# Two gate tiles of a convolution layer computed ahead of the last pair's banded products

### What is the reference?

```python
def conv_mixer(h, w_in, dw, dw_b, ln_g, ln_b, w_out):
    a, b, g = jnp.split(h @ w_in, 3, axis=-1)          # 1024 -> 3 x 2048
    u = a * jax.nn.sigmoid(b)
    u = lax.conv_general_dilated(                      # depthwise, width 31
        u, dw[:, None, :].astype(u.dtype), window_strides=(1,),
        padding=[(CONV_K // 2, CONV_K // 2)],
        dimension_numbers=('NWC', 'WIO', 'NWC'),
        feature_group_count=D_INNER) + dw_b
    u = jax.nn.silu(layer_norm(u, ln_g, ln_b))         # norm over the 2048 channels
    return (u * jax.nn.silu(g)) @ w_out

# every layer
hp = rms_norm(xp, norm_g[i]) * (1.0 + sc_p) + sh_p
xp = xp + gt_p * op
```

### What does the change do?

TensorE computes the gate products of channel tiles 0 and 1 behind the banded products of the seventh pair (pr 6) and ahead of those of the last. ScalarE applies their SiLU there and writes it to EG, a part of WB[0], where it stays until VectorE's product z. GpSimd loads the gate weights of tiles 0 to 3 during the seventh pair; behind the last pair it then issues the output weights 0 and 1, and goes on with gate tile 4.

```diff
+        EG = [WB[0][:, i * T:(i + 1) * T] for i in range(2)]
+        EARLY = (0, 1)
...
                     for k in range(2):
                         conv_dw(l, 2 * pr + k)
                         mod_drain(mods_after(pr, 2 + k))
+                    if pr == 6:
+                        for ct in EARLY:
+                            for bi in BI:
+                                conv_gate(l, ct, bi)
...
                 for ct, bi in GATES:
-                    t0, n = BLKS[bi]
-                    pg = claim(("g", l, ct, bi), ring=CONV)
-                    q.wait_ge(wg_in[ct % 4], ("g", l, ct))
-                    for kt in range(7):
-                        e.matmul(pg[:, :n], lhsT=gate_weights(ct)[:, kt, :], rhs=HT[:, kt, t0:t0 + n], start=(kt == 0), stop=False)
-                    e.matmul(pg[:, :n], lhsT=gate_weights(ct)[:, 7, :], rhs=HT[:, 7, t0:t0 + n], start=False, stop=True).then_inc(*pe_done.mark(("g", l, ct, bi)))
+                    if ct not in EARLY:
+                        conv_gate(l, ct, bi)
                 tail(l, lambda ft, bi: conv_o(l, ft, bi))
...
# ScalarE
                     for ct in (2 * pr, 2 * pr + 1):
                         conv_evict(l, j, ct)
+                    if pr == 6:
+                        for ct in EARLY:
+                            for bi, (t0, n) in enumerate(BLKS):
+                                q.wait_ge(u8_in[0], ("u8", l, 6))
+                                q.wait_ge(pe_done, ("g", l, ct, bi))
+                                e.activation(out=EG[ct][:, t0:t0 + n], in_=ps[banks.where[("g", l, ct, bi)]][:, :n], func=AF.Silu).then_inc(*act_done.mark(("free", ("g", l, ct, bi))))
...
-                    q.wait_ge(pe_done, ("g", l, ct, bi))
                     if i >= 2:
                         q.wait_ge(dve_done, ("z", l) + GATES[i - 2])
-                    e.activation(out=TB[2 * (i % 2)][:, :n], in_=ps[banks.where[("g", l, ct, bi)]][:, :n], func=AF.Silu).then_inc(*act_done.mark(("free", ("g", l, ct, bi))))
+                    if ct not in EARLY:
+                        q.wait_ge(pe_done, ("g", l, ct, bi))
+                        e.activation(out=TB[2 * (i % 2)][:, :n], in_=ps[banks.where[("g", l, ct, bi)]][:, :n], func=AF.Silu).then_inc(*act_done.mark(("free", ("g", l, ct, bi))))
                     q.wait_ge(dve_done, ("t1", l, ct, bi))
...
# VectorE, conv_z
-                e.tensor_tensor(out=conv_out(ct, bi), in0=by_phase(TB[2 * (i % 2) + 1], bi), in1=by_phase(TB[2 * (i % 2)], bi), op=ALU.mult).then_inc(*dve_done.mark(("z", l, ct, bi)))
+                gate = EG[ct][:, t0:t0 + n] if ct in EARLY else TB[2 * (i % 2)][:]
+                e.tensor_tensor(out=conv_out(ct, bi), in0=by_phase(TB[2 * (i % 2) + 1], bi), in1=by_phase(gate, bi), op=ALU.mult).then_inc(*dve_done.mark(("z", l, ct, bi)))
...
# GpSimd
                         if pr < 7:
                             mod_drain(mods_after(pr, k))
+                        if pr == 6:
+                            conv_wg(l, j, 2 * k)
+                            conv_wg(l, j, 2 * k + 1)
...
-                for ct in range(16):
+                conv_wo(l, j, 0)
+                conv_wo(l, j, 1)
+                for ct in range(4, 16):
                     conv_wg(l, j, ct)
                     if ct % 2 == 1:
                         conv_wo(l, j, ct // 2)
...
# ret_vg
                     q.wait_ge(u8_in[which], ("u8", l - 1, 6 + which))
+                    q.wait_ge(dve_done, ("z", l - 1, 1, 2))
```

More of the change, by code:

```diff
@@ L485, in conv_layer, with conv_gate @@
                 for ct, bi in GATES:
-                    t0, n = BLKS[bi]
-                    pg = claim(("g", l, ct, bi), ring=CONV)
-                    q.wait_ge(wg_in[ct % 4], ("g", l, ct))
-                    for kt in range(7):
-                        e.matmul(pg[:, :n], lhsT=gate_weights(ct)[:, kt, :], rhs=HT[:, kt, t0:t0 + n], start=(kt == 0), stop=False)
-                    e.matmul(pg[:, :n], lhsT=gate_weights(ct)[:, 7, :], rhs=HT[:, 7, t0:t0 + n], start=False, stop=True).then_inc(*pe_done.mark(("g", l, ct, bi)))
-                tail(l, lambda ft, bi: conv_o(l, ft, bi))
+                    if ct not in EARLY:
+                        conv_gate(l, ct, bi)
+                tail(l, lambda ft, bi: conv_o(l, ft, bi))
+            def conv_gate(l, ct, bi):
+                t0, n = BLKS[bi]
+                pg = claim(("g", l, ct, bi), ring=CONV)
+                q.wait_ge(wg_in[ct % 4], ("g", l, ct))
+                for kt in range(7):
+                    e.matmul(pg[:, :n], lhsT=gate_weights(ct)[:, kt, :], rhs=HT[:, kt, t0:t0 + n], start=(kt == 0), stop=False)
+                e.matmul(pg[:, :n], lhsT=gate_weights(ct)[:, 7, :], rhs=HT[:, 7, t0:t0 + n], start=False, stop=True).then_inc(*pe_done.mark(("g", l, ct, bi)))
             def conv_o(l, ft, bi):
```

### Where does the old version spend its time?

The page is one execution under the profiler, slowest core; times in us unless marked ns, Lnnn a source line. Parts: engine busy times, 40 slices in busy tenths (PEclk is TensorE's granted clock), DMA queues, the critical chain, the costliest instruction groups (busy, mean ns, idle before and its releaser), DMA issues.

```text
span 1633.3 us, 29558 instructions; the slowest of 8 cores (1624.9 to 1633.3 us)
## 1 busy us (share of the span) xinstructions
PE 1508.3 (92%) x9624; PEld 833.6 (51%) x9624; DVE 952.7 (58%) x1838; ACT 855.0 (52%) x1769; POOL 171.2 (10%) x287
## 2 busy tenths in 40 slices
PE   1699997999999999999878999899999999999995
PEld 0366665544544545545435666645454455454552
DVE  1444434992646675765864344379545667666686
ACT  2723335774555737456472233467554674554844
POOL 4012210110000000001301121111000000010000
PEclk9799998999999999999999999999999999999998
DMA  9778886654045562627734898645602726164243
GB/s 208 124 130 156 147 149 109 101 81 103 1 104 143 110 149 33 156 71 161 138 58 82 142 169 156 118 84 98 129 1 47 199 46 156 59 142 117 75 94 129
DMA packets 131523, 182.68 MB, mean 112 GB/s; under 512 B 11952, under 2 KB 59056, under 8 KB 131120
## 3 DMA queue, kind: packets, MB, share of 16 engines
q0 software_dynamic: 59968, 94.91, 37.3%
q1 hardware_dynamic: 71408, 85.89, 17.6%
HBM read 206.18 MB, written 47.19 MB: 155 GB/s over the span
## 4 chain that ended last, share of the span: by engine, by line
PE 72%; DVE 10%; DMA 6%; issue 5%; ACT 4%; SPq 1%; DVEq 0%; ACTq 0%; POOL 0%; POOLq 0%
PE ps L434 15%; PE ps L523 12%; PE ps L502 8%; PE ps L514 7%; PE ps L599 5%; PE ps L446 5%; PE ps L574 3%; DVE TFS L1126 3%; DMA XT<-xT 3%; PE ps L435 2%; DVE AR L1070 2%; PE ps L600 2%; PE ps L524 2%; PE ps L560 2%; PE ps L559 2%
## 5 line engine op out<-in xcount | busy, mean ns | idle before, releaser
L523 PE MATMUL ps<-WB,HT 128*128 128x512 bf16 x1120 | 267.8, 379 | 11.2 <-DVE AR L1172 7.3
L434 PE MATMUL ps<-HT,WA 128*128 128x512 bf16 (+1 forms) x1260 | 260.6, 349 | 14.3 <-ACT HT L703 8.4
L1075 DVE SCALAR_TENSOR_TENSOR XT<-ps,MOD,XT 128x512 f32<-128x512 f32 (+1 forms) x240 | 151.2, 658 | 104.6 <-PE ps L504 56.5
L434 PEld LDWEIGHTS ps<-HT,WA 128*128 128x128 bf16 x1260 | 122.5, 99 | 122.1 <-issue 22.2
L523 PEld LDWEIGHTS ps<-WB,HT 128*128 128x128 bf16 x1120 | 108.2, 98 | 143.0 <-issue 16.4
L1030 DVE TENSOR_TENSOR WB<-ps,FST 128x512 bf16<-128x512 f32 (+1 forms) x96 | 57.7, 602 | 202.7 <-ACT FST L719 199.3
L719 ACT ACTIVATE FST<-ps 128x512 f32<-128x512 f32 (+1 forms) x96 | 50.3, 525 | 223.8 <-PE ps L435 217.9
L502 PE MATMUL ps<-AR 128*128 128x512 bf16 (+1 forms) x720 | 137.6, 343 | 1.9 <-DVE TFS L1128 1.9
L490 PE MATMUL ps<-HT,WA 128*128 128x512 bf16 (+1 forms) x672 | 136.3, 343 | 3.2 <-ACT TB L790 2.1
L514 PE MATMUL ps<-HT,WA 128*128 128x512 bf16 (+1 forms) x672 | 135.5, 343 | 2.0 <-DVE AR L1172 2.0
L681 ACT ACTIVATE TB<-XT 128x512 bf16<-128x512 f32 (+1 forms) x120 | 63.8, 555 | 107.0 <-DVE XT L1075 77.5
(11 more groups left out here) (194 smaller groups left out, 2580.6 us busy)
## 6 DMA issues: line engine op xcount, KB each, us to landing
st<-FST SPq DMA_DIRECT2D x160, 256.0 KB, 2.6
WA<-cwin POOLq DMA_DIRECT2D x92, 256.0 KB, 5.5
WB<-rwvg POOLq DMA_DIRECT2D x16, 1024.0 KB, 11.5
AR<-WB SPq DMA_DIRECT2D x128, 90.0 KB, 6.4
ADA<-adaw POOLq DMA_DIRECT2D x32, 256.0 KB, 7.1
FST<-adaw POOLq DMA_DIRECT2D x32, 256.0 KB, 7.2
AR<-cwout POOLq DMA_DIRECT2D x16, 512.0 KB, 6.4
WA<-rwqk POOLq DMA_DIRECT2D x32, 256.0 KB, 6.4
```

The costliest lines, as they stand in the source:

```text
L434: e.matmul(pa[:, :n], lhsT=w[:, kt, :], rhs=HT[:, kt, t0:t0 + n], start=(kt == 0), stop=False)
L523: e.matmul(pv[:], lhsT=HT[:, kt, t * 128:(t + 1) * 128], rhs=wv[:, kt, :], start=(kt == 0), stop=False)
L1075: e.scalar_tensor_tensor(out=XT[:, ft, t0:t0 + n], in0=pbank(key)[:, :n], scalar=MODS[l][:, 16 + ft, cond_of(bi):cond_of(bi) + 1], in1=XT[ ...
```

### How long did it take before?

| what | value |
|---|---|
| time, median of 3 runs | 1638.37 us |
| span of the profiled execution (slowest core) | 1633.3 us |
| spans of the 8 cores | 1624.9 to 1633.3 us |
| TensorE busy | 1508.3 us (92%) |
| VectorE busy | 952.7 us (58%) |
| ScalarE busy | 855.0 us (52%) |
| TensorE waits for the DMA AR<-WB at L446 | 11.9 us, 2 times |
| stretch 290 to 320 us, gates of layer 0: TensorE, VectorE, ScalarE busy | 29.23, 27.24, 22.57 us |
| share of the span in the chain that ended last: TensorE, VectorE, DMA | 72%, 10%, 6% |

### Faster or slower?

The edit hardly moved the run time (+0.38%).

The changed kernel takes 1643.28 us against 1638.32 us before (medians of 6 runs each). The ratio is 1.0038, 95% interval 1.0027 to 1.0049: it compares the fast runs alone, whose means are 1643.2 and 1637.0 us, and leaves out one slow run of the kernel before, of 1902.25 us. That is 6.2 us slower; the measured time lies inside the stated range.

The account below looks back on a forecast made before the run. The prediction took VectorE to bound the gate stage, so TensorE time saved there brings nothing. Early gates 0.7, table load 1.4 and weight loads 1.6 us sum to 3.7 us slower: 1642.1 us, range 1636.5 to 1646.5.

Parts of the forecast that it names:

- The gates against the hole: Ahead of the last pair: six early gate blocks, 8.7 us, fill holes costing 9.3 and 7.4 us; 0.7 us lost in all.
- The table load: Gate stage's first SiLU: its table load now stands behind the wait for the first normalised block; 0.7 us per layer, 1.4 us.
- The loads beside the transfer: Behind the last pair: 0.5 MB more weights load beside the transfer the last sums wait for; 0.8 us per layer, 1.6 us.
- The gate stage: VectorE is the slower partner, so TensorE time taken out brings nothing; if bound by TensorE, up to 17 us back.

### Why the prediction of 1642.1 us, a little slower, came out

The time was forecast at 3.7 us above the kernel before; it came 6.2 us above, in the range. The direction and the three costs were right. Two of the sizes were too small, and the third, for the loads, came out near only as an average of two unlike layers.

**The main cause.** The change puts 8.65 us of gate products on the path ahead of the last pair and gets back only the hole that stood there, a wait for the rearranged input of 4.1 to 7.0 us and up to 2.7 us of half clock behind it. From the end of the seventh pair's products to the end of the last pair's it took 13.94 us in layer 0 and 13.18 in layer 2 (means of the cores) and takes 14.74 and 14.73 now: 2.35 us of the 6.2, the largest of three costs. The other two are a table load that now lies on the path, 1.95 us, and weight loads beside a transfer that the last sums wait for, 1 to 2 us. The TensorE time that is saved later is worth nothing. With 84 of these matmuls left out of the kernel before, its time stayed (ratio 0.9997 to that kernel), and its gate stage took 61.43 us as always; the changed kernel's took 61.47, with 20.5 us of waits for banks on its slowest core, where there had been 2.1. With the other two costs removed, moving one tile instead of two took the last pair to 12.41 and 11.75 us and the kernel from a ratio of 1.0003 to 0.9977, 0.2% faster than before the change.

**The gates against the hole: right mechanism, size off.** The prediction set six blocks at 8.7 us (8.65 measured) against holes of 9.3 and 7.4 us and so a loss of 0.7 us in all. The traces show 2.35 us. The holes were read off the slowest core of one execution, where they were the longest: that core's stretches were 15.73 and 13.64 us, the means 13.94 and 13.18. A fixed piece of work had been weighed against the largest sample of a wait that varies.

**The table load: right mechanism, size a little low.** It was forecast that taking the first SiLUs out of the gate stage leaves the table load behind the wait for the first normalised block, for 0.7 us per layer. It cost 0.98: from the last sum to the first product z 12.22 us before and 13.20 after, and 12.22 again with a one-column SiLU ahead of the stage. The step that was off is the moment at which the load starts: the prediction took 295.0 us, where ScalarE had become free, but the block left VectorE only at 295.22 and its SiLU had started at 295.32, and the load stands there. It puts the SiLU back by 1.30 us; before the change the SiLU had ended at 296.13 and z began at 296.54, when VectorE came to it, and that slack absorbed 0.3 us. The Trainium skill ("ScalarE: Activation LUTs", What ACT_TABLE_LOAD costs) gives 1283 ns for the load and 1380 ns of drain, 2.66 us a switch. The trace agrees on the load, 1.28 us, but the next activation begins 0.02 us behind it and the path lengthened by 0.98 us; here the measurement decides.

**The loads beside the transfer: near in sum, partly by luck.** Since the gate weights of tiles 4 and 5 no longer had to wait for their buffers, 0.5 MB more was queued beside the transfer that the last channel sums wait for; 0.8 us per layer was taken. The pair of traces shows 2.07 us in layer 0 and none in layer 2; over four traces it is about 1.2 us in the two layers together, with a scatter nearly as large, so 1.6 was not far off. With the extra 0.5 MB held back the mean span of the cores fell by 1.0 us, with a standard error of 0.5. With all these loads held until the sums were done, the stretch from the last banded product to the last sum fell to 18.95 to 19.03 us on every core, from means of 19.84 and 19.44 before the change. The prediction left out the second half of the cost: on the three cores where the sums of layer 0 waited 3.28 to 3.82 us, TensorE ran them at half clock, one sum in 0.43 us instead of 0.22. The Trainium skill ("DMA: Bandwidth & Descriptors", Queues, rings and completion order) says that each DMA engine takes the queues that have work in turns, packet by packet. The traces fit this but do not show the turns: on the slowest cores the transfer took 12.06 us beside 2.0 MB of weights, 10.03 beside 1.5 MB.

**The gate stage: right.** It was forecast that VectorE sets it and that TensorE would only fill its banks sooner and wait. On the slowest core it waited 9.96 us in each layer, and the stage did not change.

The sum of the three is 2.35 + 1.95 + 2.05 = 6.4 us in the profiled pair, or 5.5 us with 1.2 us for the loads; the interval of the ratio is 4.4 to 8.0 us. With the table ahead and the loads held, the kernel is at a ratio of 1.0003 (0.9991 to 1.0014). How the last term's 2.05 us divide between the extra load and chance is left open.

### What carries over to other kernels?

Work moved into a wait is paid in full and refunded only up to the length of that wait, so compare it with the wait on every core and in every layer, not with the longest one, and move the largest piece that still fits. If the stage that it leaves is bound by another engine, this refund is all there is. Then look for what the moved instructions did by standing where they stood: here they had loaded a table ahead of a wait and had held back a load that now runs beside a transfer on the path.

### What did the runs show of the hardware?

A short wait of TensorE costs its clock only sometimes. With one tile early, waits of 0.51 to 3.20 us stood ahead of the same 40 banded products in 16 places. Behind one of 2.22 us they took 4.60 us, with a granted clock of 0.79 over the 8 us from there; behind waits of 2.19 and 3.20 us on other cores they took 2.99, the figure of full clock. The last channel sums show the same: they ran at half clock behind a wait of 2.11 us on one core of the kernel with gate products left out, and at full clock behind waits of 2.19 and 2.30 us in the kernel before. The two levels are 1.2 and 2.4 GHz, and the wait's length alone did not decide between them here.

A transfer's delay by other loads can cost twice. In the changed kernel's layer 0 on its slowest core the last sums had waited 3.64 us, and the granted clock over the next 7 us was 0.60, so the sums of the last four tiles took 7.3 us (282.22 to 289.55) where the kernel before took 5.1 (279.27 to 284.32). The kernel before, its first and last of these sums:

```profile
279.27 0.38 PE L482 MATMUL ps<-AR,ONESI 128*128 128x512 bf16 x1 [0.37 <-DMA AR<-TFS]
...
284.05 0.27 PE L484 MATMUL ps<-TB,ONESI 128*128 128x256 bf16 x1
```
